# GpSimd's x1 work moved around the last LayerNorm 1 in a fused decoder layer with a mixture of experts

### What does this kernel compute?

```python
x = layer_norm(ALPHA * x + g1 * (mixed @ w_out), ln1_g, ln1_b)        # x1
h2 = x * (1.0 + sc2) + sh2
scores = sigmoid(h2 @ w_router)                # 16 experts in 4 groups
biased = scores + b_router
# best group by the sum of its two best, then the two best experts in it
weights = sel / sum(sel)                       # sel: scores of the two chosen
for e in range(16):
    hid = silu(h2 @ w_gate[e]) * (h2 @ w_up[e])
    out += combine[..., e:e + 1] * (hid @ w_down[e])
x = layer_norm(ALPHA * x + g2 * out, ln2_g, ln2_b)
```

### Which lines change?

On GpSimd, `to_x1` of a tile no longer runs one tile late: tiles 0 and 1 are made right behind their own root, tiles 2 and 3 behind all scatters, where only tile 3 stood. On VectorE, the expert weights of the tokens (`weigh`) are split off from `place`, and for the first pair they stand behind the copy to `hT`. On ScalarE, the high part of the first expert's up weights stands ahead of the wait for the scatters. On TensorE the counts of short products are other ones. `residual` gets an argument that no caller uses.

```diff
@@ -844,10 +844,11 @@
 
             count(0)
             pe.wait_ge(pj_free[0], PJ_END // 2 + ST)
-            keep_busy(20)
+            keep_busy(16)
             turn_x1(ST - 1)
+            keep_busy(6)
             router(ST - 1)
-            keep_busy(20)
+            keep_busy(14)
             count(1)
             keep_busy(6)
 
@@ -952,9 +953,9 @@
                     for slot in range(2):
                         expert(slot, 2 * g + slot, g)
             with pe.Else():
-                keep_busy(44)
+                keep_busy(38)
                 sel_turn(0, 0)
-                for i in range(18):
+                for i in range(9):
                     pe.matmul(banks[4][:, 0:P], ones[:], ones[:], start=True, stop=True)
                 pe.wait_ge(hs_lo_r, 1)
                 sel_product(banks[2], 0, 0, 0, range(4), edge=True).then_inc(g_used, 1)
@@ -1160,10 +1161,10 @@
                         act.activation(silu_t[:, f % 2, :], banks[2 * (f % 2)][:], ACT.Silu).then_inc(silu_r, 1)
             with act.Else():
                 w_high(0, 0, 0, edge=True)
+                w_high(0, 0, 1)
                 act.wait_ge(scattered, 16 * 2 * ST)
                 sel_load(0, 0)
                 sel_load(1, 1)
-                w_high(0, 0, 1)
                 h_sel(0, 0)
                 sel_load(0, 2)
                 silu_of(0)
@@ -1401,9 +1402,9 @@
                         dve.scalar_tensor_tensor(out=tokens[:, t, cut], in0=tokens[:, t, cut], scalar=rstd[:, t:t + 1],
                                                  in1=bc[:, 5, cut], op0=ALU.mult, op1=ALU.add).then_inc(done, 1)
 
-            def residual(t):
-
-                for half in range(2):
+            def residual(t, halves=range(2)):
+
+                for half in halves:
                     n = 2 * t + half
                     span = slice(512 * half, 512 * half + 512)
                     dve.wait_ge(pj_full, PJ_END + 1 + n)
@@ -1411,8 +1412,9 @@
                     dve.wait_ge(pj_free[half], PJ_END // 2 + 1 + t)
                     dve.scalar_tensor_tensor(out=tokens[:, t, span], in0=tokens[:, t, span], scalar=ALPHA,
                                              in1=gated[:, half, :], op0=ALU.mult, op1=ALU.add).then_inc(res_step, 1)
-                dve.wait_ge(res_step, 2 * t + 2)
-                layer_norm(t, 0)
+                if 1 in halves:
+                    dve.wait_ge(res_step, 2 * t + 2)
+                    layer_norm(t, 0)
 
             step = [0]
 
@@ -1496,8 +1498,7 @@
             def place(pair):
 
                 tiles = slice(PAIR * pair, PAIR * pair + PAIR)
-                score_r, biased, m_, comb = (r[k][:, tiles, :] for k in ("score", "biased", "m", "comb"))
-                top, inv = one["a"][:, tiles], one["b"][:, tiles]
+                biased = r["biased"][:, tiles, :]
                 dve.wait_ge(count_full, pair + 1)
                 if pair:
                     link(dve.tensor_reduce(most[:], sc_ps[1][:, ST * E:ST * E + E], AX_X, ALU.max))
@@ -1508,6 +1509,12 @@
                 of_chosen(slot_f, biased, tiles)
                 dve.tensor_copy(slot_i[:, 2 * PAIR * pair:2 * PAIR * (pair + 1)].rearrange("p (t c) -> p t c", c=2),
                                 slot_f[:, :, tiles].rearrange("p c t -> p t c")).then_inc(slots_r, 1)
+
+            def weigh(pair):
+
+                tiles = slice(PAIR * pair, PAIR * pair + PAIR)
+                score_r, m_, comb = (r[k][:, tiles, :] for k in ("score", "m", "comb"))
+                top, inv = one["a"][:, tiles], one["b"][:, tiles]
                 link(dve.tensor_tensor(comb, m_, score_r, ALU.mult))
                 link(dve.tensor_reduce(top, comb, AX_X, ALU.add))
                 link(dve.reciprocal(inv, top))
@@ -1528,8 +1535,10 @@
             place(0)
             dve.wait_ge(h2t_full, 2 * ST)
             dve.tensor_copy(hT[:, 4:8, (ST - 1) * P:S], tr_ps[1][:].rearrange("p (k n) -> p k n", k=4)).then_inc(h2_ready, 1)
+            weigh(0)
             choose(1)
             place(1)
+            weigh(1)
 
             def w_low(slot, e, which, us, edge=False):
 
@@ -1721,8 +1730,8 @@
 
             for t in range(ST):
                 root(t, 0)
-                if t:
-                    to_x1(t - 1)
+                if t < 2:
+                    to_x1(t)
             pool.wait_ge(slots_init, 16 * 4 * MIXERS)
 
             def scatter(t):
@@ -1736,7 +1745,8 @@
 
             for t in range(ST):
                 scatter(t)
-            to_x1(ST - 1)
+            for t in (2, 3):
+                to_x1(t)
             pool.wait_ge(most_r, 1)
             most_pool = pool.value_load(most_i[0:1, 0:1], min_val=0, max_val=S)
             with pool.If(most_pool > CAP):
```

### What did one profiled run look like?

One profiled execution on the slowest core, in us unless ns is written; L12 is line 12 of the kernel. 1 busy time (PEld: TensorE's weight loads), 2 busy tenths in 40 slices (PEclk: granted clock), 3 DMA queues, 4 the chain that ended last, 5 costly groups with the idle time before them and its releaser, 6 DMA issues.

```text
span 965.2 us, 12338 instructions
## 1 busy us (share of the span) xinstructions
PE 879.0 (91%) x4391; PEld 690.5 (72%) x4391; DVE 638.9 (66%) x995; ACT 457.2 (47%) x647; POOL 322.0 (33%) x186
## 2 busy tenths in 40 slices
PE   4599999999999999998999998799999999999930
PEld 4377777887778777886777455698888888888820
DVE  4537645494446655472383358639999999999847
ACT  1144554524453364513453111247876877868621
POOL 0325344353537644555636035420000000000076
PEclk9889999999999999999999999699999999999975
DMA  8925356265643546269546914839999999999652
GB/s 295 336 106 181 109 175 208 88 164 166 211 136 109 171 154 240 87 79 281 175 131 213 344 60 144 309 138 378 398 397 403 397 398 400 399 399 398 252 181 102
DMA packets 139058, 224.70 MB, mean 233 GB/s; under 512 B 12960, under 2 KB 74740, under 8 KB 138760
## 3 DMA queue, kind: packets, MB, share of 16 engines
q1 hardware_dynamic: 131960, 198.99, 60.0%
q10 hardware_dynamic: 4752, 16.78, 4.4%
q0 software_dynamic: 2304, 8.39, 2.4%
HBM read 209.16 MB, written 23.17 MB: 241 GB/s over the span
## 4 chain that ended last, share of the span: by engine, by line
PE 58%; issue 13%; DVE 12%; POOL 9%; ACT 3%; SPq 3%; DMA 2%; DVEq 0%; POOLq 0%; ACTq 0%
PE sc_both L897 5%; PE sc_both L895 5%; PE sc_both L896 5%; PE pj_both L656 4%; PE pj_both L794 4%; PE pj_both L658 4%; PE pj_both L657 4%; PE bank L927 2%; PE bank L929 2%; PE bank L928 2%; DVE arena L1291 2%; DVE best L1289 2%; POOL arena L1674 2%; PE pj_both L843 2%; POOL wlo L1651 2%
## 5 line engine op out<-in xcount | busy, mean ns | idle before, releaser
L1651 POOL TENSOR_TENSOR wlo<-arena,whi 128x1024 fp32r<-128x1024 f32 x64 | 154.1, 2411 | 236.8 <-ACT whi L988 222.0
L656 PE MATMUL pj_both<-h_hi,whi 128*128 128x512 f32 x448 | 180.7, 403 | 6.4 <-POOL wlo L1651 5.0
L658 PE MATMUL pj_both<-h_hi,wlo 128*128 128x512 f32 x448 | 175.4, 392 | 0.0
L657 PE MATMUL pj_both<-h_lo,whi 128*128 128x512 f32 x448 | 175.3, 391 | 0.0
L1540 DVE TENSOR_TENSOR w_lo<-arena,w_hi_u 128x1024 fp32r<-128x1024 f32 x96 | 112.3, 1219 | 6.7 <-ACT w_hi_u L1110 6.7
L1540 DVE TENSOR_TENSOR w_lo<-arena,w_hi_g 128x1024 fp32r<-128x1024 f32 x96 | 112.2, 1218 | 3.0 <-ACT w_hi_g L1110 3.0
L656 PEld LDWEIGHTS pj_both<-h_hi,whi 128*128 128x128 f32 x448 | 84.5, 189 | 28.6 <-issue 10.4
L1751 POOL DMA_INDIRECT arena<-y_slots,slot_i x8 | 7.8, 981 | 286.1 <-DMA y_slots<-soft 284.2
L1110 ACT ACTIVATE w_hi_u<-arena 128x1024 fp32r<-128x1024 f32 x96 | 95.3, 1056 | 11.8 <-DMA x_slots<-h_rows,slot_i 6.9
L897 PE MATMUL sc_both<-w_lo,hs_hi 128*128 128x512 f32 x256 | 100.0, 391 | 0.0
L1110 ACT ACTIVATE w_hi_g<-arena 128x1024 fp32r<-128x1024 f32 x96 | 95.2, 1056 | 8.1 <-DVE most_i L1504 8.0
(11 more groups left out here) (221 smaller groups left out, 1653.8 us busy)
## 6 DMA issues: line engine op xcount, KB each, us to landing
arena<-in_w_exp_gate SPq DMA_DIRECT2D x16, 2048.0 KB, 15.8
arena<-in_w_exp_up SPq DMA_DIRECT2D x16, 2048.0 KB, 16.7
arena<-in_w_exp_down SPq DMA_DIRECT2D x16, 2048.0 KB, 15.3
arena<-in_w_ada SPq DMA_DIRECT2D x48, 512.0 KB, 5.2
arena<-in_w_merge_gate SPq DMA_DIRECT2D x32, 512.0 KB, 3.8
arena<-in_w_in SPq DMA_DIRECT2D x28, 512.0 KB, 4.6
arena<-row_bias SPq DMA_DIRECT2D x16, 640.0 KB, 5.5
x_slots<-in_x SPq DMA_DIRECT2D x16, 512.0 KB, 5.1
```

Source lines behind the costliest of these rows:

```text
L656: pe.matmul(ps[:], whi[:, slot, k, :], h_hi[:, k, :], start=(k == 0), stop=False)
L657: pe.matmul(ps[:], whi[:, slot, k, :], h_lo[:, k, :], start=False, stop=False)
L658: mm = pe.matmul(ps[:], wlo[:, slot, k, :], h_hi[:, k, :], start=False, stop=(k == KC - 1))
L1651: pool.tensor_tensor(wlo[:, slot], raw[:, slot], whi[:, slot].bitcast(F32), ALU.subtract).then_inc(lo_r, 1)
```

### How long did it take before?

| what | value |
|---|---|
| median of 3 runs | 966.97 us |
| the profiled execution's own time | 967.01 us |
| its span in the trace | 965.2 us |
| mean granted TensorE clock | 0.963 of full speed |
| PE busy | 879.0 us (91%) |
| DVE busy | 638.9 us (66%) |
| ACT busy | 457.2 us (47%) |
| POOL busy | 322.0 us (33%) |
| chain that ended last | PE 58%, issue 13%, DVE 12%, POOL 9%, ACT 3%, DMA 2% |
| granted clock from 600 to 605 us, 605 to 612, 612 to 620 | 0.88, 0.50, 0.66 |
| DMA from 672 to 860 us | 399 to 400 GB/s, PE busy all the time |

### What was predicted before the run?

A serial chain from the last LayerNorm 1 to the first expert product was taken to bound the stretch. 5.5 us gained ahead, cut by x1 work meeting the subtractions, left 3.4 us: 963.5 us, range 959.5 to 966.3.

### What happened to the run time?

Run time went down by 0.78%.

The kernel takes 958.98 us (median of 4 runs, 958.52 to 960.36) where it took 966.98 us beside it: the ratio is 0.9922, with a 95% interval of 0.9907 to 0.9936. That is 8.0 us less by the medians and 7.5 us by the ratio, where 3.5 us were forecast.

A forecast was written before the change was run, and what follows sets the result against it.

The forecast's parts named there:

- An earlier first product moves the end by as much: From the first expert product at 640.82 us on, TensorE and DMA engines are full, so an earlier start moves the end equally.
- GpSimd's x1 work lengthens VectorE's two last operations of the last LayerNorm 1 by 2.1 us each: Last LayerNorm 1 on VectorE: operations of 3.35 and 2.31 us give back 2.1 + 2.1 us without x1 work behind the last root.
- Only the last tile's LayerNorm counts: The serial chain was taken from the last LayerNorm 1 on; tile 2's LayerNorm was put at nothing.
- The router may run up to 1.7 us faster: Router on TensorE, 3.60 us at half clock, may shrink by up to 1.7 us as short products keep TensorE busy.
- The other terms: Ahead of the choice: 2.1 + 2.1 us from two VectorE operations, 1.4 us from the hT copy, less 0.7 us for six short products.
- the 5.5 us: Forecast gain for the choice of experts of the second pair and all behind it.
- The x1 work meets the subtractions of the up weights and takes part of the gain: Behind the last scatter, four alternating pairs of 2.2 + 1.16 us delay the tokens' low part: gain 3.4 us, not 7.
- the 15.0 us forecast: Forecast stretch from the end of the last scatter, 622.4 us, to the first expert product, near 637.4 us.
- Nothing is saturated in this stretch: Between the out projection and the first expert no engine is full; a serial chain sets the time.
- The shorter rows of short products only uncover the rest: Shorter rows of short products on TensorE bring no gain of their own, only uncover the 3.4 us gain; no separate size.

### Why the direction was right and the gain more than twice the forecast

The main cause is that GpSimd's making of x1 no longer runs beside VectorE's LayerNorm 1 of the last two tiles. With that move alone made in the kernel before, the kernel takes 4.6 us less by the ratio of the runs (0.9952 with an interval of 0.9935 to 0.9968, where the whole change has 0.9922, or 7.5 us), and in its trace the first expert product starts 5.9 us earlier, of the 7.8 us that the whole change brings.

It is not the only cause. With all of the change but that move the kernel took 4.4 us less (0.9955, 0.9938 to 0.9972), although in its trace the product starts only 3.0 us earlier. The first of these traces is of the fastest execution of its kernel and the second of the slowest, so the traces may well set the move's share too high. By the run times each part by itself brings about as much as the other, and how the gain divides between them stays open. What the rest is made of was not taken apart, but for the counts of short products: the old counts in the changed kernel cost 1.5 us by the ratios, with intervals that overlap, and 1.7 us in the trace.

**An earlier first product moves the end by as much: right.** From the first expert product to the end the kernel took 324.4 us before and takes 323.8 us after.

**GpSimd's x1 work lengthens VectorE's two last operations of the last LayerNorm 1 by 2.1 us each: right.** They went from 3.35 and 2.31 us to 1.28 and 0.15 us. The rows of before show both. The operation over 1024 elements took 3.35 us beside a GpSimd operation of 2.34 us, where its like took 1.29 us just ahead of it, and the small one ended at 605.43 us, right behind GpSimd's second operation (602.19 and 3.21 us, so 605.40):

```profile
602.19 3.21 POOL L1720 TENSOR_TENSOR tokens<-tokens,bc 128x1024 f32<-128x1024 f32 x1
```

The Trainium skill, "SBUF — State Buffer", section "SBUF: two separate sides", says that a VectorE operation with two inputs in SBUF and a GpSimd operation that reads SBUF use one port pair under an exclusive lock, so that the later one waits for all of the other. This case's traces agree: the first operation ended 1.08 us behind GpSimd's first (603.19 and 602.11 us), and the second, with 128x1 elements, took 2.31 us where it takes 0.15 us alone.

**Only the last tile's LayerNorm counts: wrong, and this is the step that failed.** The forecast took the choice of experts of the second pair to start 5.5 us earlier; it started 9.0 us earlier. The prediction put tile 2 at nothing, whose LayerNorm met the x1 work of tile 1 in the same way. The kernel before shows it, with the residual of the last tile behind it:

```profile
580.75 2.35 POOL L1718 TENSOR_TENSOR tokens<-tokens,bc 128x1024 f32<-128x1024 f32 x1
580.82 3.36 DVE L1388 SCALAR_TENSOR_TENSOR h_rows<-h_rows,rstd,bc 128x1024 f32<-128x1024 f32 x1 [0.77 <-POOL rstd L1711]
...
584.11 2.31 DVE L1390 SCALAR_TENSOR_TENSOR shift<-mv,rstd 128x1 f32<-128x1 f32 x1
...
593.44 0.69 DVE L1410 TENSOR_TENSOR soft<-pj_both,bc 128x512 f32<-128x512 f32 x1
```

Behind it stands the choice of experts of the first pair, and behind that the residual of the last tile, which in the kernel before still had both its halves to do although TensorE had long finished the first. With the x1 work of tiles 0 and 1 put back where it was in the changed kernel, and that of tiles 2 and 3 left, the last LayerNorm's final operation started 2.5 us later, TensorE's wait for it grew to 3.16 us, its clock fell, and the first product came 3.9 us later (3.5 us by the ratios). In the kernel after, the last residual waits 1.55 us for TensorE, so no more was to be had there.

**The router may run up to 1.7 us faster: right as a mechanism, and mis-sized in the sum.** The other terms, 2.1, 2.1 and 1.4 less 0.7 us, make 4.9 us, so the 5.5 us hold 0.6 us of it. The router fell from 3.60 to 1.86 us. Its clock went with how long TensorE idled ahead of the transposes, 4.33 us before and 0.63 us after: with the 16 short products ahead of the transposes removed from the changed kernel, TensorE idled 4.33 us again, the granted clock was 0.50 from 600 to 605 us, the router took 3.43 us and the first product came 3.6 us later. With the old counts of short products in the changed kernel the router took 1.96 us, so with the shorter LayerNorms the new counts were not needed for the clock. But with the x1 work put back in the changed kernel TensorE idled 5.22 us, and the router, behind the six short products, still took only 2.22 us in the execution traced. So the other parts may give back most of the router's time without the shorter LayerNorms; no run isolated which.

**The x1 work meets the subtractions of the up weights and takes part of the gain: right, but its price was set too high.** The four subtractions took 13.27 us, where four pairs of 2.2 and 1.16 us make 13.4 us. The forecast held that without this meeting the first product would come 3.6 us earlier still (a gain of 7 us and not 3.4). With the x1 work held back until the subtractions were done, they took 4.6 us and the product came only 1.1 us earlier, because the gathered tokens were not there sooner: TensorE then waited 0.33 us for them. So it is in part luck that the 15.0 us forecast between the end of the last scatter and the first product met 14.7 us: with the contention gone 13.5 us would have been left, which the wait for the gather fills.

**Nothing is saturated in this stretch: wrong.** In the kernel before, the DMA engines, which load the first experts' weights then, were full at its start; the columns are the stretch, its length, busy time (and instructions) of PE, PEld, DVE, ACT and POOL, granted clock, DMA share and GB/s:

```profile
600.00:605.00 5.00, 1.44 (x8) 1.04 (x8) 5.00 (x2) 0.60 (x1) 4.92 (x2) 0.88 1.05 392
605.00:612.00 7.00, 3.72 (x17) 3.73 (x18) 2.91 (x12) 0.09 (x2) 4.21 (x5) 0.50 0.99 362
```

Before, the loads were over ahead of the last scatters; now these scatters meet them. The last scatter ends 9.5 us earlier, but the gather can be issued only 6.3 us earlier. The last section has the rows; that the loads hold the scatters up is argued and not shown.

**The shorter rows of short products only uncover the rest: right.** With the old counts in the changed kernel the low part of the tokens was ready 1.5 us before TensorE had done its 18 short products, and the first product came 1.7 us later than in the changed kernel.

**Added up**, against a common mark on TensorE: 2.5 us by the earlier start of the last LayerNorm's final operation, 2.1 us by that operation itself, 2.8 us from there to the router's start (the small operation behind it and the weights behind the copy, less the six short products), and 1.7 us in the router make 9.1 us, of which the choice of the second pair shows 9.0. The 3.6 us above the 5.5 us forecast are the first term, which was put at nothing, and 1.1 us of the last. Of this the first product keeps 7.8 us.

### What carries over to other kernels?

When one engine's side work slows another's operations, look for every place where the two meet ahead of the end of the chain, not only the last one: a delay one tile earlier reached the end here through the program order of VectorE. A few microseconds taken from a chain that TensorE waits for can pay twice, as the wait itself had halved the clock for what came next. And work moved off one place on the chain should be laid against the work at its new place, operation by operation, and its price there checked against what else the chain waits for.

### What was not expected of the hardware?

- The last scatter ended 6.4 us before ScalarE could issue the gather (618.86 to 625.28 us), where it was 3.2 us before (627.86 to 631.03 us). The DMA engines were full while these scatters were issued (share 1.03 from 611 to 618 us), and less so before (0.66 from 622 to 628 us), where the loads were over ahead of them (0.18 from 618 to 622 us). The first row is of the kernel after, the second of the kernel before:

```profile
611.00:618.00 7.00, 1.39 (x11) 1.09 (x9) 5.51 (x16) 5.61 (x6) 4.26 (x4) 0.56 1.03 418
```

```profile
618.00:622.00 4.00, 3.19 (x29) 2.99 (x27) 2.89 (x17) 0.80 (x1) 0.17 (x1) 1.00 0.18 71
```

  The other traces fit. Counted from the start of the router of tile 2, the last scatter ended at 26.1 to 26.9 us in four kernels (the changed kernel, that with the x1 work held back, that with the old counts of short products, and the kernel before with only the x1 work moved), and the gather was issued at 32.7 to 33.0 us. In two others the scatter ended at 29.9 and 30.2 us and the gather was issued at 33.3 and 34.0. So an earlier last scatter bought almost nothing there. No run took the loads of expert weights away, so that they are the cause is argued and not shown.
- TensorE idled some 6.0 us between its row of six short products and the next row behind the branch, and 3.4 us before. No run isolated this either.
- In all runs the last two scatters of the second pair, beside VectorE's subtractions of the gate weights, took 1.22 and 1.97 us, while the last two of the first pair took 0.96 to 0.98 us. No run took the subtractions away.
